# Splitting each expert's hidden columns 448 + 448 instead of 512 + 384 in a two-layer encoder kernel

## The chip, the core and the metric

The kernel runs on one core of a Trainium2 chip. The metric is the device time of one execution in microseconds (us). Two things are called kernel below: "before", which is profiled here, and "the changed kernel", which is the subject of the prediction.

## What is computed

The reference is a trunk of two pre-norm residual layers on 256 tokens of width 1024, in fp32. Each layer has a combined input projection, three attention branches, sigmoid gates and an output projection. Layer 0 then has a dense SwiGLU block. Layer 1 has eight SwiGLU experts of hidden width 3584, of which each token uses its best two. Only the experts matter here:

```python
def swiglu(h, w_gu, w_down):
    gu = h @ w_gu
    g, u = jnp.split(gu, 2, axis=-1)
    return (jax.nn.silu(g) * u) @ w_down

def moe_swiglu(h, w_router, w_gu, w_down):
    ...
    for e in range(N_EXPERTS):
        out = out + gates[:, e:e + 1] * swiglu(ht, w_gu[e], w_down[e])
```

Per expert, w_gu is 1024 x 7168 and w_down is 3584 x 1024, so one expert's weights are 44.04 MB, and each is read from memory once.

## The kernel before, in words

All instructions are written out by hand for the five engines, and each engine runs its own list in that order; semaphores tie the lists together. The router picks tokens first. Then the eight experts run one after another, each on up to 96 token slots (a loop for more slots exists in the code and is not entered with these inputs).

**How one expert's matmuls are tiled.** The 96 slots are three groups of 32 tokens. The 3584 hidden columns are cut into four streams of 896. TensorE's 128 output partitions hold four units of 32 rows at a time; a unit is one token group with one stream's columns (`units`, three calls give 12 units). A PSUM bank is 512 fp32 columns wide and a stream has 896, so the work goes in two parts. Before, part 0 is 512 columns of each stream and part 1 is 384 (`PART_CHUNKS`, `STREAM`). The function `up` runs gate part 0, up part 0, gate part 1, up part 1. Each of the four has eight weight tiles, one for 128 rows of the input width. A tile is used by 12 matmuls of the program (line L1694), and the trace records each fp32 matmul twice, so 24 records stand for a tile.

**Between up and down.** ScalarE takes the silu of the gate banks (L987) as soon as the last gate tile of a part is done; VectorE multiplies by the up banks (L1304) after the last up tile. TensorE transposes the product in chunks of 128 hidden columns (L1706, `act_transposes`), and VectorE copies the transposed chunks out (L1312, L1313). A stream has seven chunks: before, four lie in part 0 and three in part 1. The transposes of part 0 come after the third gate tile of part 1. Those of part 1 come after the second down tile.

**Down.** 28 chunks (four streams by seven) are multiplied by w_down (L1723): 16 tiles, 12 with two chunks and four with one (`DOWN`, made by `down_tiles`). The chunks of part 0 come first. After the fourth down tile TensorE transposes the next expert's tokens (L1652).

**Loads.** One queue, SyncE's, loads all weight tiles in the order of use into a ring of 16 slots. The 48 tiles of an expert are 32 of w_gu (L589) and 16 of w_down (L596). The load of tile j + 16 is issued when TensorE has finished tile j (semaphore `w_used`). TensorE waits for a tile's slot semaphore before the first matmul on it (`moe_tile`, `landed`). The same queue loads the next expert's tokens (L609) and stores the previous expert's result (L628, L629).

Of the kernel before, what the change touches and what calls it, by code (L numbers as in the profile page):

```python
# [10 lines left out]
ALU = mybir.AluOpType  # L11
ACT = mybir.ActivationFunctionType
# [53 lines left out]
PARTS = 2  # L66
Y_STREAM = D_MODEL // STREAMS
CHUNKS = EXPERT_DIM // STREAMS // P
PART_CHUNKS = (range(0, COLS // P), range(COLS // P, CHUNKS))
STREAM = [len(js) * P for js in PART_CHUNKS]  # L70
PART_COL = (0, STREAMS * STREAM[0])
# [87 lines left out]
def down_tiles():  # L159

    tiles = []
    for js in PART_CHUNKS:
        if len(js) % 2:
            tiles += [((s, js[-1]),) for s in range(STREAMS)]
        for j in js[:len(js) // 2 * 2:2]:
            tiles += [((s, j), (s, j + 1)) for s in range(STREAMS)]
    return tiles
# [29 lines left out]
def build(nc, x_in, norm_gains, w_in, qk_gains, na_rpb, w_branch, w_out, ffn_w_gu, ffn_w_down,  # L197
# [15 lines left out]
    with ExitStack() as ctx:  # L213
# [69 lines left out]
        def pair(hi, lo, n, inner):  # L283
# [12 lines left out]
                for v, js in zip((b_raw, a2_raw), PART_CHUNKS)]  # L296
        act_rows = [a2_raw[:, TILE - CHUNKS * P:], b2_raw[:, 0:CHUNKS * P], b2_raw[:, CHUNKS * P:2 * CHUNKS * P]]
# [31 lines left out]

        at = [STREAMS * len(PART_CHUNKS[0]) * SLOTS]  # L330

# [125 lines left out]

        def landed(item, j):

            return item * (16 * MOE_TILES // MOE_RING) + 16 * (dense_loads[moe_slot(j)] + j // MOE_RING + 1)  # L460

        def act_cols(b, part):
            return act_rows[b][:, part * STREAM[0]:part * STREAM[0] + STREAM[part]]

# [79 lines left out]
        def _(sp):  # L544
# [38 lines left out]
            def load_tile(j, e):  # L583
                kind, t, c = MOE[j]
                slot = moe_slot(j)
                if kind != "d":
                    col = PART_COL[t] + (EXPERT_DIM if kind == "u" else 0)
                    width = STREAMS * STREAM[t]
                    sp.dma_start(raw_slot[slot][:, 0:width], moe_w_gu[0, e][c * P:(c + 1) * P, col:col + width])\  # L589
                        .then_inc(slot_landed[slot], 16)  # L590
                    return
                n = len(DOWN[t])
                k, j = DOWN[t][0]
                part = 0 if j in PART_CHUNKS[0] else 1
                row = PART_COL[part] + k * STREAM[part] + (j - PART_CHUNKS[part][0]) * P
                sp.dma_start(raw_slot[slot][:, 0:n * D_MODEL].rearrange("p (c n) -> p c n", c=n),  # L596
                             moe_w_down[0, e][row:row + n * P, :].rearrange("(c p) n -> p c n", p=P)).then_inc(slot_landed[slot], 16)
# [1231 lines left out]
```

## Time and profile before

| what | value |
|---|---|
| three runs | 1549.71, 1550.83, 1550.96 us; median 1550.83 |
| the profiled execution | 1550.96 us |
| its span, first to last instruction | 1549.1 us |
| TensorE busy | 1504.8 us, 97% of the span |
| VectorE, ScalarE, GpSimd busy | 31%, 22%, 7% |
| moved by DMA | 468.84 MB, mean 303 GB/s |

The profiled execution is 1.9 us longer than its span; that part lies around the instructions. A time here is a time of this one execution. "Busy" for TensorE means that some matmul is in flight, with ends that are modelled. In the rows, L1694 and the like are lines of the kernel before. PE is TensorE, PEld its weight loads, DVE VectorE, ACT ScalarE, POOL GpSimd, SPq the sequencer of SyncE that issues DMAs. PEclk is the clock that TensorE was granted, 1.00 being 2.4 GHz.

### The profile page before, as it was taken

How to read it: one execution, taken by the hardware profiler on the slowest of the kernel's cores; microseconds unless marked ns; L12 is line 12 of the kernel's file. 1: busy time of each engine (PE TensorE's matmuls, PEld its weight loads, DVE VectorE, ACT ScalarE, POOL GpSimd, SP SyncE). 2: the span in 40 equal slices, each digit the busy share in tenths (PEclk: the TensorE clock that was granted, in tenths of full speed). 3: DMA queues.
4: the chain of work that ended last, by engine and by line, in shares of the span. 5: the costliest groups of instructions: out<-in, count | busy, mean ns of one | idle time of the engine just before them, and what ended most of it. 6: DMA issues, size and time to landing. Idle time of an engine off the chain costs nothing.

```text
span 1549.1 us, 33907 instructions
## 1 busy us (share of the span) xinstructions
PE 1504.8 (97%) x15785; PEld 942.2 (61%) x15785; DVE 476.8 (31%) x737; ACT 348.2 (22%) x509; POOL 101.1 (7%) x127
## 2 busy tenths in 40 slices
PE   6999999999999998899999999999999999999997
PEld 5888889999888887445335335336345345345344
DVE  4865685555678467110010010010010010010021
ACT  5445653333455564100000000000000000000000
POOL 5502000100121001200000000000000000000000
PEclk9999999999999999899999999999999999999998
DMA  9545356755554339799999999999999999999990
GB/s 300 192 152 132 129 176 208 242 190 191 163 191 138 122 121 389 291 349 413 418 372 414 402 387 415 390 395 417 386 403 418 388 400 419 378 409 418 400 359 30
DMA packets 145459, 468.84 MB, mean 303 GB/s; under 512 B 9888, under 2 KB 64352, under 8 KB 128928
## 3 DMA queue, kind: packets, MB, share of 16 engines
q1 hardware_dynamic: 142000, 456.44, 77.9%
q0 software_dynamic: 2176, 6.29, 1.7%
q10 hardware_dynamic: 1136, 3.87, 0.7%
q8 instruction: 126, 2.06, 0.5%
q14 instruction: 21, 0.17, 0.0%
HBM read 460.67 MB, written 9.05 MB: 303 GB/s over the span
## 4 chain that ended last, share of the span: by engine, by line
PE 91%; DVE 4%; DMA 1%; ACT 1%; issue 1%; POOL 1%; SPq 0%; ACTq 0%; POOLq 0%
PE bank L1694 37%; PE bank L1723 19%; PE bank L1394 10%; PE bank L1395 10%; PE bank L1396 10%; PE bank L1706 1%; DMA w_slot<-in_w_in 1%; DVE w_slot_lo L488 1%; PE bank L1444 1%; PE bank L1458 1%; PE bank L1429 1%; DVE neg_max L1127 0%; PE bank L1642 0%; PE bank L1652 0%; DVE soft_area L1114 0%
## 5 line engine op out<-in xcount | busy, mean ns | idle before, releaser
L1694 PE MATMUL bank<-w_slot,a 128*32 128x512 f32 (+1 forms) x5376 | 510.7, 539 | 0.7 <-ACT a L977 0.7
L1694 PEld LDWEIGHTS bank<-w_slot,a 128*32 128x32 f32 x5376 | 178.7, 110 | 322.3 <-issue 319.2
L488 DVE TENSOR_TENSOR w_slot_lo<-w_slot,w_hi_lo 128x2048 fp32r<-128x2048 f32 (+1 forms) x93 | 213.1, 2300 | 110.4 <-ACT w_hi_lo L481 109.5
L481 ACT CAST w_hi_lo<-w_slot 128x2048 fp32r<-128x2048 f32 (+1 forms) x93 | 173.9, 1877 | 126.1 <-PE bank L1396 114.8
L1723 PE MATMUL bank<-w_slot,b 128*32 128x256 f32 x3072 | 170.3, 379 | 0.0
L1304 DVE TENSOR_TENSOR a<-a,bank 128x512 f32<-128x512 f32 (+1 forms) x16 | 9.9, 621 | 518.3 <-PE bank L1694 518.3
L1723 PEld LDWEIGHTS bank<-w_slot,b 128*32 128x32 f32 x3072 | 98.3, 110 | 67.2 <-issue 4.4
L1394 PE MATMUL bank<-w_hi_lo,a_lo 128*128 128x512 f32 x312 | 124.1, 398 | 8.2 <-DVE a_lo L1033 3.3
L1394 PE MATMUL bank<-b_lo,w_hi_lo 128*128 128x256 f32 x448 | 127.3, 284 | 2.2 <-ACT gate_area L850 1.4
L1395 PE MATMUL bank<-b_lo,w_hi_lo 128*128 128x256 f32 x448 | 126.7, 283 | 0.0
L1396 PE MATMUL bank<-b_lo,w_slot_lo 128*128 128x256 f32 x448 | 126.7, 283 | 0.0
L1395 PE MATMUL bank<-w_slot_lo,a_lo 128*128 128x512 f32 x312 | 123.2, 395 | 0.0
L1396 PE MATMUL bank<-w_hi_lo,a_lo 128*128 128x512 f32 x312 | 122.8, 394 | 0.0
L1394 PE MATMUL bank<-a_lo,w_hi_lo 128*128 128x256 f32 x384 | 111.9, 291 | 2.2 <-DVE w_slot_lo L488 2.2
L987 ACT ACTIVATE a<-bank 128x512 f32<-128x512 f32 (+1 forms) x16 | 8.7, 544 | 452.4 <-PE bank L1694 452.4
L1395 PE MATMUL bank<-a_lo,w_hi_lo 128*128 128x256 f32 x384 | 108.5, 283 | 0.0
L1396 PE MATMUL bank<-a_lo,w_slot_lo 128*128 128x256 f32 x384 | 108.4, 282 | 0.0
L1394 PEld LDWEIGHTS bank<-b_lo,w_hi_lo 128*128 128x128 f32 x448 | 85.9, 192 | 3.4 <-ACT gate_area L850 1.8
L1395 PEld LDWEIGHTS bank<-b_lo,w_hi_lo 128*128 128x128 f32 x448 | 85.9, 192 | 0.5
L1396 PEld LDWEIGHTS bank<-b_lo,w_slot_lo 128*128 128x128 f32 x448 | 85.9, 192 | 0.0
L1723 PE MATMUL bank<-w_slot,a 128*32 128x256 f32 x1536 | 84.3, 379 | 0.0
L1394 PEld LDWEIGHTS bank<-a_lo,w_hi_lo 128*128 128x128 f32 x384 | 73.3, 191 | 11.3 <-issue 8.6
(191 smaller groups left out, 1327.1 us busy)
## 6 DMA issues: line engine op xcount, KB each, us to landing
w_slot<-in_moe_w_gu SPq DMA_DIRECT2D x112, 1024.0 KB, 11.6
w_slot<-in_moe_w_gu SPq DMA_DIRECT2D x112, 768.0 KB, 10.5
w_slot<-in_moe_w_down SPq DMA_DIRECT2D x80, 1024.0 KB, 10.3
w_slot<-in_w_in SPq DMA_DIRECT2D x44, 1024.0 KB, 5.1
w_slot<-in_ffn_w_gu SPq DMA_DIRECT2D x22, 1024.0 KB, 5.1
w_hi<-in_moe_w_gu SPq DMA_DIRECT2D x16, 1024.0 KB, 13.9
w_slot<-in_moe_w_down SPq DMA_DIRECT2D x32, 512.0 KB, 9.7
w_hi<-in_moe_w_down SPq DMA_DIRECT2D x16, 1024.0 KB, 11.0
```

What stands on the lines that cost most here:

```text
L481: nc.scalar.copy(hi_slot[n % HI_RING][:, 0:WIDTH[n]], raw[:, 0:WIDTH[n]]).then_inc(hi_ready, 1)
L488: eng.tensor_tensor(lo, raw, hi, ALU.subtract).then_inc(lo_ready, 1)
L1304: nc.vector.tensor_tensor(v, v, bank[3 + b][:, 0:STREAM[part]], ALU.mult).then_inc(act_ready, 1)
L1394: nc.tensor.matmul(place, lhs[0], rhs[0], start=first, stop=False)
L1395: nc.tensor.matmul(place, lhs[0], rhs[1], start=False, stop=False)
L1396: return nc.tensor.matmul(place, lhs[1], rhs[0], start=False, stop=last)
L1429: last = nc.tensor.matmul(score_bank(d, e)[:, b * SEQ:(b + 1) * SEQ], qkT[rows, qc, b * P:(b + 1) * P], qkT[rows, kc, :], start=True, stop ...
L1444: last = nc.tensor.transpose(prob_bank(v, k)[:, kc * SEQ + b * P:kc * SEQ + (b + 1) * P], soft(2 * v + e)[:, b, col:col + P], ident)
L1458: last = nc.tensor.matmul(pv_bank(v)[rows, 0:SEQ], v_sb[:, kc, vcol:vcol + HEAD], probT_of(v, g, e)[:, kc, :], start=g == 0 and kc == 0, s ...
L1694: last = nc.tensor.matmul(bank[first_bank + b][g * TOKENS:(g + 1) * TOKENS, 0:width], pickedT[:, c, i * TOKENS:(i + 1) * TOKENS], w[:, s * ...
L1706: last = nc.tensor.transpose(bank[3 + b][:, n * P:(n + 1) * P], act_rows[b][:, j * P:(j + 1) * P], ident)
L1723: last = nc.tensor.matmul(y_place(b)[g * TOKENS:(g + 1) * TOKENS, :], actT[part][:, k, j - PART_CHUNKS[part][0], i * TOKENS:(i + 1) * TOKENS],
```

## The change

The hidden columns of each stream are now split 448 + 448. All four runs of `up` have tiles of 128 x 1792 (896 KB), where before there were 16 tiles of 1024 KB and 16 of 768 KB. Since 448 is three and a half chunks, chunk 3 lies across the two parts. Part 0 now owns chunks 0 to 2 and part 1 owns chunks 3 to 6. So nine transposes come early and twelve late, where before it was twelve and nine; the two activation buffers change places to fit. The hidden columns are dealt out differently in memory order too, so the w_down rows of chunk 3 come from two places: each of its four one-chunk tiles is loaded by two DMAs of 64 partitions. The other down tiles hold two chunks: chunks 0 and 1 (or 4 and 5) of one stream, or chunk 2 (or 6) of two neighbouring streams. Down now has six two-chunk tiles, four one-chunk tiles and six two-chunk tiles; before it had eight, four and four. The number of matmuls is the same. `landed` now counts the additional DMAs.

```diff
--- before.py
+++ after.py
@@ -64,11 +64,12 @@
 TOKEN_GROUPS = SLOTS // TOKENS
 STREAMS = 4
 PARTS = 2
+STREAM = EXPERT_DIM // STREAMS // PARTS
+PART = STREAMS * STREAM
 Y_STREAM = D_MODEL // STREAMS
 CHUNKS = EXPERT_DIM // STREAMS // P
-PART_CHUNKS = (range(0, COLS // P), range(COLS // P, CHUNKS))
-STREAM = [len(js) * P for js in PART_CHUNKS]
-PART_COL = (0, STREAMS * STREAM[0])
+PART_CHUNKS = (range(0, STREAM // P), range(STREAM // P, CHUNKS))
+SPLIT_CHUNK = STREAM // P
 MOE_RING = 16
 SCATTER_BANKS = (3, 4, 5, 2)
 
@@ -159,11 +160,12 @@
 def down_tiles():
 
     tiles = []
-    for js in PART_CHUNKS:
-        if len(js) % 2:
-            tiles += [((s, js[-1]),) for s in range(STREAMS)]
-        for j in js[:len(js) // 2 * 2:2]:
-            tiles += [((s, j), (s, j + 1)) for s in range(STREAMS)]
+    for part, js in enumerate(PART_CHUNKS):
+        js = [j for j in js if j != SPLIT_CHUNK]
+        if part:
+            tiles += [((s, SPLIT_CHUNK),) for s in range(STREAMS)]
+        tiles += [((s, js[0]), (s, js[1])) for s in range(STREAMS)]
+        tiles += [((s, js[2]), (s + 1, js[2])) for s in range(0, STREAMS, 2)]
     return tiles
 
 
@@ -293,8 +295,8 @@
         pickedT = a_raw[:, D_MODEL:D_MODEL + DC * SLOTS].rearrange("p (c t) -> p c t", t=SLOTS)
         came = [a_raw[:, 0:D_MODEL], w_hi_raw[:, 2 * TILE:2 * TILE + D_MODEL], w_hi_raw[:, 2 * TILE + D_MODEL:], late[:, :]]
         actT = [v[:, 0:STREAMS * len(js) * SLOTS].rearrange("p (s j t) -> p s j t", s=STREAMS, j=len(js))
-                for v, js in zip((b_raw, a2_raw), PART_CHUNKS)]
-        act_rows = [a2_raw[:, TILE - CHUNKS * P:], b2_raw[:, 0:CHUNKS * P], b2_raw[:, CHUNKS * P:2 * CHUNKS * P]]
+                for v, js in zip((a2_raw, b_raw), PART_CHUNKS)]
+        act_rows = [a2_raw[:, TILE - PARTS * STREAM:], b2_raw[:, 0:PARTS * STREAM], b2_raw[:, PARTS * STREAM:2 * PARTS * STREAM]]
         qkT = qkT_area[:, :].rearrange("p (c t) -> p c t", t=SEQ)
         bias = bias_sb[:, :].rearrange("p (b h k) -> p b h k", b=BLOCKS, h=NA_HEADS)
         score_area, prob_area = [soft_area[:, i * 6 * SEQ:(i + 1) * 6 * SEQ] for i in range(2)]
@@ -327,7 +329,7 @@
         rope_cs = attn_cst[:, C_ROPE - C_BAND:C_ZERO - C_BAND].rearrange("p (r s b d) -> p r s b d", r=2, s=2, b=BLOCKS)
         ffn_act = [score_area[:, i * 512:(i + 1) * 512] for i in range(2)]
 
-        at = [STREAMS * len(PART_CHUNKS[0]) * SLOTS]
+        at = [STREAMS * len(PART_CHUNKS[1]) * SLOTS]
 
         def cut(n):
             at[0] += n
@@ -455,12 +457,16 @@
         def by_expert(rows):
             return rows[0:rows.shape[0] // ROWS * ROWS, :].rearrange("(e t) n -> e t n", t=ROWS)
 
+        def tile_dmas(j):
+            kind, t, _ = MOE[j]
+            return 2 if kind == "d" and len(DOWN[t]) == 1 else 1
+
         def landed(item, j):
 
-            return item * (16 * MOE_TILES // MOE_RING) + 16 * (dense_loads[moe_slot(j)] + j // MOE_RING + 1)
-
-        def act_cols(b, part):
-            return act_rows[b][:, part * STREAM[0]:part * STREAM[0] + STREAM[part]]
+            slot = moe_slot(j)
+            mine = [i for i in range(MOE_TILES) if moe_slot(i) == slot]
+            before = dense_loads[slot] + sum(tile_dmas(i) for i in mine if i <= j)
+            return item * (16 * sum(tile_dmas(i) for i in mine)) + 16 * before
 
         def y_place(b):
 
@@ -584,17 +590,24 @@
                 kind, t, c = MOE[j]
                 slot = moe_slot(j)
                 if kind != "d":
-                    col = PART_COL[t] + (EXPERT_DIM if kind == "u" else 0)
-                    width = STREAMS * STREAM[t]
-                    sp.dma_start(raw_slot[slot][:, 0:width], moe_w_gu[0, e][c * P:(c + 1) * P, col:col + width])\
+                    col = t * PART + (EXPERT_DIM if kind == "u" else 0)
+                    sp.dma_start(raw_slot[slot][:, 0:PART], moe_w_gu[0, e][c * P:(c + 1) * P, col:col + PART])\
                         .then_inc(slot_landed[slot], 16)
                     return
-                n = len(DOWN[t])
-                k, j = DOWN[t][0]
-                part = 0 if j in PART_CHUNKS[0] else 1
-                row = PART_COL[part] + k * STREAM[part] + (j - PART_CHUNKS[part][0]) * P
-                sp.dma_start(raw_slot[slot][:, 0:n * D_MODEL].rearrange("p (c n) -> p c n", c=n),
-                             moe_w_down[0, e][row:row + n * P, :].rearrange("(c p) n -> p c n", p=P)).then_inc(slot_landed[slot], 16)
+                w = moe_w_down[0, e].rearrange("(g r) n -> r g n", r=STREAM)
+                (s, k), *other = DOWN[t]
+                if not other:
+                    half = STREAM - SPLIT_CHUNK * P
+                    sp.dma_start(raw_slot[slot][0:half, 0:D_MODEL], w[STREAM - half:, s, :]).then_inc(slot_landed[slot], 16)
+                    sp.dma_start(raw_slot[slot][half:P, 0:D_MODEL], w[0:P - half, STREAMS + s, :]).then_inc(slot_landed[slot], 16)
+                    return
+                part, row = divmod(k * P, STREAM)
+                g = part * STREAMS + s
+                if other[0][0] == s:
+                    src = w[row:row + 2 * P, g, :].rearrange("(c p) n -> p c n", p=P)
+                else:
+                    src = w[row:row + P, g:g + 2, :]
+                sp.dma_start(raw_slot[slot].rearrange("p (c n) -> p c n", c=2), src).then_inc(slot_landed[slot], 16)
 
             def load_first(before, e):
 
@@ -984,7 +997,8 @@
                 for part in range(PARTS):
                     act.wait_ge(w_used, moe_used(item, MOE_PLACE[("g", part, DC - 1)]))
                     for b in range(TOKEN_GROUPS):
-                        nc.scalar.activation(act_cols(b, part), bank[b][:, 0:STREAM[part]], ACT.Silu).then_inc(silu_done, 1)
+                        nc.scalar.activation(act_rows[b][:, part * STREAM:(part + 1) * STREAM], bank[b][:, 0:STREAM],
+                                             ACT.Silu).then_inc(silu_done, 1)
                 if more:
                     act.wait_ge(w_used, moe_used(item, MOE_PLACE[("u", PARTS - 1, DC - 1)]))
                     picked_out(item + 1)
@@ -1300,8 +1314,8 @@
                     dve.wait_ge(w_used, moe_used(item, MOE_PLACE[("u", part, DC - 1)]))
                     for b in range(TOKEN_GROUPS):
                         dve.wait_ge(silu_done, item * (PARTS * TOKEN_GROUPS) + (part * TOKEN_GROUPS + b + 1))
-                        v = act_cols(b, part)
-                        nc.vector.tensor_tensor(v, v, bank[3 + b][:, 0:STREAM[part]], ALU.mult).then_inc(act_ready, 1)
+                        v = act_rows[b][:, part * STREAM:(part + 1) * STREAM]
+                        nc.vector.tensor_tensor(v, v, bank[3 + b][:, 0:STREAM], ALU.mult).then_inc(act_ready, 1)
 
                 def act_out(part):
 
@@ -1674,7 +1688,7 @@
 
                 def up(kind, part, after=None):
 
-                    first_bank, width = 3 * "gu".index(kind), STREAM[part]
+                    first_bank = 3 * "gu".index(kind)
                     for c in range(DC):
                         w = moe_tile(item, kind, part, c)
                         if kind == "g" and part == 0 and c == 0:
@@ -1691,9 +1705,9 @@
                             if kind == "g" and part == 0 and c == 0 and b == Y_ORDER[0] and first:
                                 pe.wait_ge(last_y_copied, item + 1)
                             for g, i, s in units(b):
-                                last = nc.tensor.matmul(bank[first_bank + b][g * TOKENS:(g + 1) * TOKENS, 0:width],
+                                last = nc.tensor.matmul(bank[first_bank + b][g * TOKENS:(g + 1) * TOKENS, 0:STREAM],
                                                         pickedT[:, c, i * TOKENS:(i + 1) * TOKENS],
-                                                        w[:, s * width:(s + 1) * width], start=c == 0, stop=c == DC - 1)
+                                                        w[:, s * STREAM:(s + 1) * STREAM], start=c == 0, stop=c == DC - 1)
                         last.then_inc(w_used, 1)
                         if after is not None and c == 2:
                             after()
@@ -1713,7 +1727,7 @@
                             pe.wait_ge(y_copied, item * 2 + 2)
                         pe.wait_ge(silu_done, (item + 1) * (PARTS * TOKEN_GROUPS))
                     part = 0 if DOWN[t][0][1] in PART_CHUNKS[0] else 1
-                    if part and DOWN[t - 1][0][1] in PART_CHUNKS[0]:
+                    if len(DOWN[t]) == 1 and DOWN[t][0][0] == 0:
                         pe.wait_ge(actT_ready, (item + 1) * (PARTS * TOKEN_GROUPS))
                     final = t == len(DOWN) - 1
                     for b in Y_ORDER:
```

On TensorE, one expert of before reads as follows, from its first gate tile to its last down tile. Names with w_slot and w_hi are ring slots, a and b on the right are the token or activation buffers, and cst is the identity used for transposes; the records count the program's matmuls.

```order
L1694 MATMUL bank<-w_slot,a 32x512 x168
L1694 MATMUL bank<-w_hi,a 32x512 x24
L1694 MATMUL bank<-w_slot,a 32x384 x36
L1706 MATMUL bank<-cst,a 128x128 x4
L1706 MATMUL bank<-cst,b 128x128 x8
L1694 MATMUL bank<-w_slot,a 32x384 x132
L1694 MATMUL bank<-w_hi,a 32x384 x24
L1723 MATMUL bank<-w_slot,b 32x256 x48
L1706 MATMUL bank<-cst,a 128x128 x3
L1706 MATMUL bank<-cst,b 128x128 x6
L1723 MATMUL bank<-w_slot,b 32x256 x48
```

The same place of the changed kernel on the same engine:

```order
L1708 MATMUL bank<-w_slot,a 32x448 x168
L1708 MATMUL bank<-w_hi,a 32x448 x24
L1708 MATMUL bank<-w_slot,a 32x448 x36
L1720 MATMUL bank<-cst,a 128x128 x3
L1720 MATMUL bank<-cst,b 128x128 x6
L1708 MATMUL bank<-w_slot,a 32x448 x132
L1708 MATMUL bank<-w_hi,a 32x448 x24
L1737 MATMUL bank<-w_slot,a 32x256 x48
L1720 MATMUL bank<-cst,a 128x128 x4
L1720 MATMUL bank<-cst,b 128x128 x8
L1737 MATMUL bank<-w_slot,a 32x256 x48
```

The places of the transposes and all counts of matmuls stay. The widths are level, and three transposes have moved from the first place to the second.

On SyncE's queue, the loads of w_gu part 1 and of w_down for one expert, before:

```order
L589 DMA w_slot<-in_moe_w_gu 128x1536 [waits w_used] x5
L589 DMA w_hi<-in_moe_w_gu 128x1536 [waits w_used] x2
L596 DMA w_slot<-in_moe_w_down 128x2x1024 [waits w_used] x8
L596 DMA w_slot<-in_moe_w_down 128x1024 [waits w_used] x4
L596 DMA w_slot<-in_moe_w_down 128x2x1024 [waits w_used] x2
L596 DMA w_hi<-in_moe_w_down 128x2x1024 [waits w_used] x2
```

And in the changed kernel (the pair L601, L602 stands four times; the first two pairs are shown):

```order
L594 DMA w_slot<-in_moe_w_gu 128x1792 [waits w_used] x5
L594 DMA w_hi<-in_moe_w_gu 128x1792 [waits w_used] x2
L610 DMA w_slot<-in_moe_w_down 128x2x1024 [waits w_used] x6
L601 DMA w_slot<-in_moe_w_down 64x1024 [waits w_used]
L602 DMA w_slot<-in_moe_w_down 64x1024
L601 DMA w_slot<-in_moe_w_down 64x1024 [waits w_used]
L602 DMA w_slot<-in_moe_w_down 64x1024
```

The one-chunk tiles come two tiles earlier, and each is two DMAs on half of the partitions behind one wait.

## Rows read from the trace of the kernel before

**Rows 1.** The page's head: span, busy time, and DMA in 40 slices.

```profile
span 1549.1 us, 33907 instructions
...
PE 1504.8 (97%) x15785; PEld 942.2 (61%) x15785; DVE 476.8 (31%) x737; ACT 348.2 (22%) x509; POOL 101.1 (7%) x127
...
DMA  9545356755554339799999999999999999999990
```

**Rows 2.** The chain that ended last, shares of the span by line.

```profile
PE bank L1694 37%; PE bank L1723 19%; PE bank L1394 10%; PE bank L1395 10%; PE bank L1396 10%; PE bank L1706 1%; DMA w_slot<-in_w_in 1%; DVE w_slot_lo L488 1%; PE bank L1444 1%; PE bank L1458 1%; PE bank L1429 1%; DVE neg_max L1127 0%; PE bank L1642 0%; PE bank L1652 0%; DVE soft_area L1114 0%
```

**Rows 3.** The chain in time: one expert, then the last down tiles (start, length, what).

```profile
747.70 47.01 PE bank L1694 x456
794.70 1.46 PE bank L1706 x12
796.16 25.29 PE bank L1694 x312
821.46 5.18 PE bank L1723 x96
826.64 1.14 PE bank L1706 x9
827.77 5.32 PE bank L1723 x96
833.09 0.81 PE bank L1652 x8
833.90 26.04 PE bank L1723 x480
...
1503.51 31.26 PE bank L1723 x576
```

**Rows 4.** Waits of TensorE from 635.2 to 1535 us (total, times, longest).

```profile
PE bank L1694 <- ACT a L977: 0.7, 1, 0.7
```

**Rows 5.** The page's DMA issues of the experts (KB each, us to landing).

```profile
w_slot<-in_moe_w_gu SPq DMA_DIRECT2D x112, 1024.0 KB, 11.6
w_slot<-in_moe_w_gu SPq DMA_DIRECT2D x112, 768.0 KB, 10.5
w_slot<-in_moe_w_down SPq DMA_DIRECT2D x80, 1024.0 KB, 10.3
...
w_slot<-in_moe_w_down SPq DMA_DIRECT2D x32, 512.0 KB, 9.7
```

**Rows 6.** Line L589 from 640 to 1500 us: issues (ns), and time to landing.

```profile
L589 SPq DMA_DIRECT2D w_slot<-in_moe_w_gu x209: 327/328/477, 640.7 to 1459.5; - x105
...
DMA to landing us min/median/max: 4.2/10.6/14.9
```

**Rows 7.** Busy time by stretch; the last three numbers: clock, DMA share, GB/s.

```profile
747.70:794.70 47.00, 47.00 (x457) 14.63 (x450) 2.31 (x4) 1.95 (x4) 0.00 (x0) 1.00 1.01 385
770.00:790.00 20.00, 20.00 (x195) 6.11 (x188) 1.03 (x2) 0.00 (x0) 0.00 (x0) 1.00 1.02 355
821.50:859.90 38.40, 38.40 (x693) 23.29 (x689) 3.17 (x9) 1.23 (x3) 0.00 (x0) 1.00 1.02 417
859.90:972.17 112.27, 112.27 (x1477) 49.44 (x1469) 7.56 (x19) 4.43 (x10) 0.00 (x0) 1.00 1.02 401
```

**Rows 8.** VectorE in time, same expert (start, length, what, idle before).

```profile
789.57 1.28 DVE L1304 TENSOR_TENSOR b<-b,bank 128x512 f32<-128x512 f32 x2
795.33 0.56 DVE L1312 COPY b<-bank 128x384 f32<-128x384 f32 x1 [4.48 <-PE bank L1706]
...
797.13 0.28 DVE L1313 COPY b<-bank 128x128 f32<-128x128 f32 x1
...
822.00 1.01 DVE L1304 TENSOR_TENSOR b<-b,bank 128x384 f32<-128x384 f32 x2
827.15 0.46 DVE L1312 COPY a<-bank 128x288 f32<-128x288 f32 x1 [4.14 <-PE bank L1706]
...
828.59 0.25 DVE L1313 COPY a<-bank 128x96 f32<-128x96 f32 x1
```

## The prediction, made before the changed kernel ran

> **What bounds the kernel now.** I read the page's head first: TensorE is busy for 1504.8 of 1549.1 us, the other engines for a third of the span at most [rows 1]. The DMA slices come next: from the sixteenth slice on the 16 DMA engines are at nine tenths or more, so in the second half two resources look full and the busy shares cannot say which one sets the time. The chain of waits says it: L1694 and L1723, the experts' up and down matmuls, are 37% and 19% of the span, and no transfer of expert weights is in the chain [rows 2]. In time order one expert is nothing but TensorE work, eight pieces end to end: 47.01 + 1.46 + 25.29 + 5.18 + 1.14 + 5.32 + 0.81 + 26.04 = 112.25 us [rows 3]. The list of TensorE's waits settles it: over 900 us of experts there is one wait, 0.7 us, for ScalarE, and none for a DMA [rows 4]. So the experts are bound by TensorE, with the DMA close behind, and the granted clock is 1.00, that is 2.4 GHz, in every stretch that I look at [rows 7].
>
> **The change, part by part.** For each expert:
>
> Up matmuls. There are 768 records before and after; 384 were 512 columns wide and 384 were 384 wide, now all are 448. The piece of 25.29 us holds 312 records of 384 columns, 81.1 ns each. The piece of 47.01 us holds all 384 records of 512 columns and 72 of 384: (47.01 - 72 x 0.0811) / 384 = 107.2 ns each. A down record, 256 columns, is 26.04 / 480 = 54.25 ns [rows 3]. Over 256, 384 and 512 columns the steps are 26.8 and 26.1 ns for 128 columns, nearly one line. A width of 448 is not in the trace. Its ends are the neighbours: 81.1 ns would give 62.3 us for 768 records, 10.0 us less than the 72.3 us of now, and 107.2 ns would give 82.3 us, 10.0 us more. The middle of the two neighbours is 94.15 ns, 768 x 94.15 ns = 72.3 us, so no change; the line from 256 to 512 columns gives 94.0 ns, 72.2 us, 0.1 us less per expert and 1.1 us less for eight. I take the middle, since three widths lie so near one line, and keep the 1.1 us for the range.
>
> Down matmuls and transposes. Down keeps 672 records of 256 columns (5.18 + 5.32 + 26.04 us). The transposes were 12 in 1.46 us and nine in 1.14 us, and are now nine and 12 [rows 3]. The sum is unchanged: 0.
>
> ScalarE and VectorE. Silu and product do the same columns in two equal parts, so the totals stay; what counts is whether each is done in time. The product of part 0 ended at 790.85 and TensorE's transposes began at 794.70, 3.85 us later [rows 3, 8]. The distance is three gate tiles: 3 x 24 x 81.1 ns = 5.8 us before and 3 x 24 x 94.15 ns = 6.8 us now, so this cover grows. The product of part 1 ended at 823.01, and its transposes began at 826.64, 3.6 us later [rows 3, 8]. The distance there is two down tiles and stays, while the products get longer: about 1.8 us for three where 1.5 us stood, which leaves 3.3 us. The copies after the late transposes now are the larger set: 2.1 us, from 795.33 to 797.41, against 1.7 us [rows 8]. Their results are needed after four further down tiles instead of six, 4 x 48 x 54.25 ns = 10.4 us. That hides 2.1 us with room. All of it costs 0; without cover it would be a few tenths of a us in each expert.
>
> Transfers, the ring. A slot is loaded again when its tile is done, and its next tile is used 15 tiles later. Tile times before: 24 x 107.2 ns = 2.57 us, 24 x 81.1 ns = 1.95 us, 2.60 us for two chunks and 1.30 us for one. The shortest way round was 15 tiles of 1.95 us, 29.2 us; the longest landing was 14.9 us [rows 6], so at least 14.3 us were to spare. Now an up tile is 2.26 us, and the shortest 15 tiles hold the four one-chunk tiles, six two-chunk tiles and five up tiles: 5.2 + 15.6 + 11.3 = 32.1 us. The cover at the same landing times is 17.2 us.
>
> Transfers, the rate. While w_down loads, before, 1.049 MB was asked for every 1.95 us, 539 GB/s, and the queue can do about 417 [rows 7]; the backlog then went back while TensorE was in the larger tiles. Now it is 0.918 MB in 2.26 us, 406 GB/s, for w_gu part 1, and 464 GB/s for two-chunk down tiles in six tiles running. The demand is more level. But TensorE never waited for the old peaks [rows 4], so levelling them gives back nothing. Over a whole expert 44.04 MB of weights and about 0.8 MB of tokens and results need 44.8 / 0.417 = 107.5 us of the 112.25, so 4.7 us are to spare if the new shapes move at the rate of the old ones.
>
> Two shapes are new. A row of a w_gu tile is 7168 bytes, between the 8192 and 6144 of before, and those tiles landed in 11.6 and 10.5 us [rows 5], in step with their size. The four one-chunk tiles are now eight DMAs of 256 KB on 64 partitions. No row shows such a DMA of weights, so I bound it: at the full rate, 0; at half the rate, 4 x 0.524 MB = 2.1 MB would take 10.0 instead of 5.0 us, 5.0 us more per expert. The Trainium skill speaks against this edit: "SBUF — State Buffer", section "Door 1: The DMA port swizzle (why [64,N] ≈ [32,N])", says that 64 neighbouring partitions reach only half of the ports, about half the bandwidth, and its section "Can I just issue two DMAs to hit both halves?" says that two such DMAs hardly help each other. By that rule the full half-rate bound holds; the spare 4.7 us per expert would be gone and the queue 0.3 us short. No row of before shows it. Even at that bound the shortage is 0.3 us x 7 experts = 2.1 us, which the ring's cover of 17.2 us takes up. So 0 either way.
>
> Issue. Four more DMAs per expert at 0.33 us [rows 6] are 1.3 us on a queue that otherwise issues one tile in about 2.3 us and waits for TensorE in between: 0. Start: the first 16 tiles are 2.1 MB lighter, about 5 us of transfer, but the first expert did not wait for them [rows 4]: 0. End: the last down tiles are 31.26 us for the same 576 records, and what follows them is untouched [rows 3]: 0.
>
> The sum is 0 on the profiled execution, 1550.96 us (span 1549.1 and 1.9 around it); the median of the three runs is 1550.83. I forecast 1550.8 us. For this case's own range I take 1.1 us down for the other line and 1.5 us for how the three runs scatter: 1549.0 to 1552.4. A change under 0.2%, 3.1 us, cannot be told from none here.
>
> **The rivals.**
>
> Slower, the DMA becomes the bound. Place: the waits in front of the up and down tiles. Price: if w_gu in rows of 7168 bytes moved only at the 355 GB/s of the slowest stretch, in which tiles of 768 KB were loading [rows 7], one expert would take 29.36 / 0.355 + 15.5 / 0.417 = 119.9 us of transfers, 7.6 us over TensorE's. Over seven experts this is 53 us, less the cover of 17: 36 us, so 1587 us. It decides from 112.25 us of transfers per expert. For it: the queue has only 4.7 us to spare, and the half-partition DMAs may take all of it. Against it: in that slow stretch the loads were held back by TensorE, one tile of 0.786 MB per 2.57 us, 306 GB/s plus the backlog, so 355 is no ceiling.
>
> Slower, width. If 448 columns cost what 512 cost, because the engine worked in steps of 128 columns, each expert grows by 10.0 us: 1631 us. Every width in the up and down rows is a multiple of 128, which leaves it possible. Against it: L1652's transposes, 96 columns wide, are 0.81 / 8 = 101 ns, those of 128 columns are 1.46 / 12 = 122 ns [rows 3].
>
> Faster, a smoother stream gives TensorE time back. If equal tiles and level transfers removed every small gap between pieces, such as 5.32 against 5.18 us for the same 96 records [rows 3], I can find at most 0.5 us per expert: 4 us, so 1546.8 us. Against it: between busy and less busy stretches of the DMA no piece changes, and TensorE is at 20.00 of 20 us in each [rows 7].
>
> The change does what it says as to sizes and order: the rows of the instruction lists show it. That it levels a demand which nothing waits for is my forecast.
>
> **How the numbers follow.** Forecast, no change: 0.89. DMA bound: 0.04. Steps of 128: 0.01. Smaller gaps: 0.06. Faster is therefore 0.06, slower 0.05 and the same 0.89. The rivals together hold less than 2 in 10, so the range is the forecast's own, opened a little to each side for unknown gaps at the part borders: 1548.8 to 1552.6.
>
> **What would show it.** The piece from the first gate tile to the third of part 1, 456 records, should be 456 x 94.15 ns = 42.9 us where it was 47.01. The next, 312 records, should be 29.4 us where it was 25.29. The expert should still take 112.2 us. TensorE should have no wait on a DMA among the experts, and the GB/s should be nearer to 400 throughout. A mean of a w_gu record other than 94 ns would make the width step wrong. Waits on w_slot, or landings above some 30 us, would make the ring step wrong. Landings of the 64-partition tiles tell the rate of half the partitions. If the time moves by over 3 us with all of these as said, then a gap that I have not seen was in the way.

## The result and the profile after

The changed kernel took 1603.5 us (median of four runs, 1598.4 to 1606.9) against 1550.9 us. The ratio is 1.0343, with a 95% interval of 1.0306 to 1.0382: 52.7 us slower, where no change was forecast. The page's head and the chain, to be read against [rows 1, 2]:

```profile
span 1603.6 us, 33939 instructions
...
PE 1517.4 (95%) x15785; PEld 934.5 (58%) x15785; DVE 476.8 (30%) x737; ACT 348.3 (22%) x509; POOL 102.2 (6%) x127
...
GB/s 291 203 141 119 151 178 237 210 184 184 164 199 113 109 259 273 397 350 417 394 336 417 386 321 417 382 301 417 385 287 417 394 285 405 388 308 403 418 328 126
...
PE bank L1708 28%; PE bank L1737 11%; PE bank L1408 10%; DMA w_slot<-in_moe_w_down 10%; PE bank L1410 9%; PE bank L1409 9%; DMA w_slot<-in_moe_w_gu 8%; DMA w_hi<-in_moe_w_down 1%; DMA w_slot<-in_w_in 1%; DVE w_slot_lo L494 1%; PE bank L1458 1%; PE bank L1472 1%; PE bank L1443 1%; PE bank L1720 1%; DVE neg_max L1141 0%
...
w_slot<-in_moe_w_gu SPq DMA_DIRECT2D x224, 896.0 KB, 21.7
w_slot<-in_moe_w_down SPq DMA_DIRECT2D x80, 1024.0 KB, 24.9
...
w_slot<-in_moe_w_down SPq DMA_DIRECT2D x64, 256.0 KB, 13.4
```

The GB/s row of before, in 40 slices as well:

```profile
GB/s 300 192 152 132 129 176 208 242 190 191 163 191 138 122 121 389 291 349 413 418 372 414 402 387 415 390 395 417 386 403 418 388 400 419 378 409 418 400 359 30
```

Transfers of expert weights, absent from the chain before, are now some 19% of it. The GB/s row falls to about 300 once per expert, where that of before stays at 372 or more from the twenty-first slice to the last but two. The landings of the w_gu tiles and the two-chunk tiles have gone from 10 to 12 us [rows 5] to 22 to 25 us. TensorE is busy for 12.6 us more and idle for 41.9 us more. Its waits for transfers from 600 us to the end (total, times, longest), where before none was waited for [rows 4]:

```profile
PE bank L1737 <- DMA w_slot<-in_moe_w_down: 32.3, 31, 3.7
PE bank L1708 <- DMA w_slot<-in_moe_w_gu: 6.3, 12, 1.1
PE bank L1737 <- DMA w_hi<-in_moe_w_down: 1.1, 1, 1.1
```

The loss is not spread evenly. These are the stretches from one expert's first gate matmul to the next one's, for experts 2 to 6 (the last three numbers are clock, DMA share and GB/s):

```profile
747.10:859.40 112.30, 112.30 (x1477) 49.51 (x1473) 7.55 (x19) 4.43 (x10) 0.00 (x0) 1.00 1.02 380
859.40:971.60 112.20, 112.20 (x1477) 49.33 (x1473) 7.55 (x19) 4.43 (x10) 0.00 (x0) 1.00 1.02 371
971.60:1092.70 121.10, 114.92 (x1476) 49.01 (x1471) 7.55 (x19) 4.43 (x10) 0.00 (x0) 0.99 1.02 367
1092.70:1218.30 125.60, 115.98 (x1477) 48.87 (x1473) 7.55 (x19) 4.44 (x10) 0.00 (x0) 0.99 1.02 366
1218.30:1342.20 123.90, 116.60 (x1473) 49.09 (x1469) 7.55 (x19) 4.44 (x10) 0.00 (x0) 0.97 1.00 363
```

Experts 2 and 3 take the 112.2 us of before [rows 7], although their transfers already move at 380 and 371 GB/s where 401 stood. The fourth to the seventh take 121.1, 125.6, 123.9 and 123.6 us, and from the eighth expert's first matmul to the end of the span it is 9.6 us more than before. So transfers fall behind from the start, and the ring hides it for three experts. The time to landing of the two-chunk down tiles (line L610) shows the backlog grow, for the windows 640 to 740, 750 to 850, 860 to 960 and 972 to 1080 us:

```profile
DMA to landing us min/median/max: 10.5/13.4/14.8
...
DMA to landing us min/median/max: 15.7/20.6/22.4
...
DMA to landing us min/median/max: 21.5/24.3/29.2
...
DMA to landing us min/median/max: 20.9/27.2/30.1
```

The place where time is lost in the second expert: 796 to 810 us, just before the one-chunk tiles move, and 810 to 828 us, when they are on the way. TensorE is busy throughout both. The third line is the same patch in the third expert.

```profile
796.00:810.00 14.00, 14.00 (x152) 4.81 (x148) 0.00 (x0) 1.42 (x3) 0.00 (x0) 1.00 1.02 408
810.00:828.00 18.00, 18.00 (x240) 8.38 (x236) 3.16 (x8) 0.00 (x0) 0.00 (x0) 1.00 1.04 246
926.00:950.00 24.00, 24.00 (x370) 12.94 (x366) 3.76 (x9) 0.86 (x2) 0.00 (x0) 1.00 1.03 260
```

In 18 us at 246 GB/s the DMA moves what takes 10.9 us at 408: 7.1 us lost. In the third expert 24 x (1 - 260/408) = 8.7 us are lost: the patch is longer there, with more transfers queued. In 18 us at 246 GB/s 4.4 MB move, twice the 2.1 MB of the four one-chunk tiles, so whole tiles queued near them are slowed too. The halves' landings in the second expert are odd as well. These are the lower halves (line L601), the upper ones (L602), and the whole tile issued 2.3 us before the first of them (L610):

```profile
DMA to landing us min/median/max: 13.6/13.7/13.8
...
DMA to landing us min/median/max: 20.7/20.9/20.9
...
DMA to landing us min/median/max: 21.7/21.7/21.7
```

The first lower half landed at 814.1 us and that whole tile at 819.9 us. So one part of the DMA's work had run several us ahead of another.

### The profile page after: what moved, and what is told of

Its sections match the earlier page's. It is cut to its first block, busy times and chain, and to the rows that moved or that the text cites. A ratio compares the mean times of both kernels' runs of the same rounds, so it can differ in the third digit from the quotient of the medians.

```text
span 1603.6 us, 33939 instructions
## 1 busy us (share of the span) xinstructions
PE 1517.4 (95%) x15785; PEld 934.5 (58%) x15785; DVE 476.8 (30%) x737; ACT 348.3 (22%) x509; POOL 102.2 (6%) x127
## 4 chain that ended last, share of the span: by engine, by line
PE 72%; DMA 20%; DVE 4%; SPq 1%; ACT 1%; issue 1%; POOL 1%; ACTq 0%; POOLq 0%
PE bank L1708 28%; PE bank L1737 11%; PE bank L1408 10%; DMA w_slot<-in_moe_w_down 10%; PE bank L1410 9%; PE bank L1409 9%; DMA w_slot<-in_moe_w_gu 8%; DMA w_hi<-in_moe_w_down 1%; DMA w_slot<-in_w_in 1%; DVE w_slot_lo L494 1%; PE bank L1458 1%; PE bank L1472 1%; PE bank L1443 1%; PE bank L1720 1%; DVE neg_max L1141 0%
## 5 line engine op out<-in xcount | busy, mean ns | idle before, releaser
L1708 PE MATMUL bank<-w_slot,a 128*32 128x448 f32 x5376 | 513.1, 539 | 7.0 <-DMA w_slot<-in_moe_w_gu 6.3
L1708 PEld LDWEIGHTS bank<-w_slot,a 128*32 128x32 f32 x5376 | 175.7, 110 | 332.6 <-issue 300.3
L1318 DVE TENSOR_TENSOR a<-a,bank 128x448 f32<-128x448 f32 x16 | 9.9, 621 | 519.3 <-PE bank L1708 519.3
L1737 PE MATMUL bank<-w_slot,a 128*32 128x256 f32 x2304 | 137.8, 392 | 23.6 <-DMA w_slot<-in_moe_w_down 23.0
L1737 PE MATMUL bank<-w_slot,b 128*32 128x256 f32 x2304 | 129.2, 380 | 9.3 <-DMA w_slot<-in_moe_w_down 9.3
L1408 PE MATMUL bank<-w_hi_lo,a_lo 128*128 128x512 f32 x312 | 123.6, 396 | 9.6 <-DVE a_lo L1047 4.3
L1737 PEld LDWEIGHTS bank<-w_slot,a 128*32 128x32 f32 x2304 | 73.3, 113 | 83.8 <-DMA w_slot<-in_moe_w_down 35.1
L1737 PEld LDWEIGHTS bank<-w_slot,b 128*32 128x32 f32 x2304 | 73.0, 110 | 64.4 <-DMA w_slot<-in_moe_w_down 18.3
L1000 ACT ACTIVATE a<-bank 128x448 f32<-128x448 f32 x16 | 8.7, 544 | 436.1 <-PE bank L1708 436.1
## 6 DMA issues: line engine op xcount, KB each, us to landing
w_slot<-in_moe_w_down SPq DMA_DIRECT2D x64, 256.0 KB, 13.4
```

The source lines that it names most:

```text
L1318: nc.vector.tensor_tensor(v, v, bank[3 + b][:, 0:STREAM], ALU.mult).then_inc(act_ready, 1)
L1408: nc.tensor.matmul(place, lhs[0], rhs[0], start=first, stop=False)
L1708: last = nc.tensor.matmul(bank[first_bank + b][g * TOKENS:(g + 1) * TOKENS, 0:STREAM], pickedT[:, c, i * TOKENS:(i + 1) * TOKENS], w[:, s ...
L1737: last = nc.tensor.matmul(y_place(b)[g * TOKENS:(g + 1) * TOKENS, :], actT[part][:, k, j - PART_CHUNKS[part][0], i * TOKENS:(i + 1) * TOKENS],
```

## Experiments: what in the change is slow

The first question was which new shape costs: the eight DMAs on half of the partitions, or the rest (rows of 7168 bytes, tiles that pair two streams, the level demand). All ratios below are against the kernel before, on the same chip as the run. The medians of before on these chips lie between 1550.9 and 1555.8 us, so times of runs on different chips are compared by their ratios. In the cuts of code the calls that count landings (`.then_inc`) and the edits to that count are left out, and "..." marks other lines left out.

**The one-chunk tiles whole, everything else as changed.**

```diff
-  sp.dma_start(raw_slot[slot][0:half, 0:D_MODEL], w[STREAM - half:, s, :])
-  sp.dma_start(raw_slot[slot][half:P, 0:D_MODEL], w[0:P - half, STREAMS + s, :])
+  sp.dma_start(raw_slot[slot][:, 0:D_MODEL], w[STREAM - P:, s, :])
```

> The changed kernel, but each one-chunk tile of w_down is loaded by one DMA of 128 partitions, from 128 neighbouring rows. Half of those rows are not the ones that chunk 3 needs, so this part of the product is computed from other weights; bytes, matmuls and order are as in the changed kernel. Theory 1 (the two DMAs of 64 neighbouring partitions are what is slow): the stretch at about 240 GB/s behind them goes and the time falls back to that of before, 1548 to 1554 us. Theory 2 (the rest of the change costs: rows of 7168 bytes, two-chunk tiles of two streams, the level demand): it stays near 1603 us.

Measured: 1555.4 us, ratio 1.0006 (0.999 to 1.0023). The whole loss is gone. The rows of 7168 bytes, the paired streams and the level split cost nothing that can be measured.

**The halves alone, in the kernel before.** Its one-chunk tiles are rows in one piece, so halving them changes only the DMAs:

```diff
+  ...
+  for h in range(2):
+      sp.dma_start(raw_slot[slot][h * 64:(h + 1) * 64, 0:D_MODEL],
+                   moe_w_down[0, e][row + h * 64:row + (h + 1) * 64, :])
```

> The kernel before with one edit: each of the four one-chunk tiles of w_down per expert is loaded by two DMAs, partitions 0 to 63 and 64 to 127; all else stays 512 + 384. Theory 1 (half of the partitions): the four tiles and those behind them drop to about 240 GB/s for some 17 us, 7 us more transfer per expert, more than the 3 to 5 us to spare: 1575 to 1610 us. Theory 2 (rows, stream pairs, level demand): no change, 1549 to 1553 us.

Measured: 1605.2 us, ratio 1.0338 (1.0302 to 1.0375), the ratio of the change itself. The edit alone, without the level split, makes the loss.

**Why halves are slow: which 64 partitions.** The same number of DMAs of the same 256 KB on 64 partitions, but even and odd. The edit is shown against the run with halves:

```diff
-      sp.dma_start(raw_slot[slot][h * 64:(h + 1) * 64, 0:D_MODEL],
-                   moe_w_down[0, e][row + h * 64:row + (h + 1) * 64, :])
+      sp.dma_start(raw_slot[slot][h:P:2, 0:D_MODEL],
+                   moe_w_down[0, e][row:row + P, :].rearrange("(i h) n -> i h n", h=2)[:, h, :])
```

> The kernel before, the four one-chunk tiles loaded by two DMAs of 64 partitions each, but the first takes the even partitions and the second the odd ones. Size and count of the DMAs are those of the run with the halves 0 to 63 and 64 to 127. Theory 1a (what is slow is that 64 neighbouring partitions reach only half of the write ports): full rate, 1549 to 1553 us. Theory 3 (64 partitions, or small DMAs, or more of them, cost as such): as slow as the neighbouring halves, above 1575 us.

Measured: 1555.2 us, ratio 1.0017 (0.9997 to 1.0037). The stretch from 808 to 843 us holds the slow patch of the second expert in all of these runs (with the halves that expert begins 4.2 us later than before's, and the patch lies at 820 to 836 us). Here it is for before, for the neighbouring halves, and for even and odd, in this order:

```profile
808.00:843.00 35.00, 35.00 (x549) 18.57 (x545) 3.17 (x9) 0.86 (x2) 0.00 (x0) 1.00 1.02 412
```

```profile
808.00:843.00 35.00, 35.00 (x525) 17.74 (x521) 3.16 (x9) 2.12 (x5) 0.00 (x0) 1.00 1.03 335
```

```profile
808.00:843.00 35.00, 35.00 (x546) 18.49 (x542) 3.17 (x9) 0.86 (x2) 0.00 (x0) 1.00 1.02 412
```

Even and odd partitions run at the full 412 GB/s and neighbouring halves at 335. So neither the size of a DMA, nor its 64 partitions, nor the number of DMAs is slow; it matters which partitions they are. The rule of the Trainium skill, "SBUF — State Buffer", section "Door 1: The DMA port swizzle (why [64,N] ≈ [32,N])", that neighbouring halves reach half of the ports each, agrees with this: 335 against 412 GB/s. No trace here shows the ports themselves.

**A second check on size and number:** two DMAs of 128 partitions by 512 columns for each one-chunk tile.

> The kernel before, each one-chunk tile loaded by two DMAs of 128 partitions by 512 columns: the same count and size (256 KB) of DMAs as with halves of the partitions, rows of 2 KB instead of 4 KB. Port theory: full rate but for the shorter rows, 1549 to 1560 us, no patch below 380 GB/s. Theory 3 (small DMAs or more of them): a patch as with the halves, about 1600 us.

Measured: 1552.6 us, ratio 0.9994 (0.9974 to 1.0014). Its stretch from 810 to 828 us, where before moves 408 GB/s:

```profile
810.00:828.00 18.00, 18.00 (x228) 7.28 (x224) 0.00 (x0) 1.25 (x3) 0.00 (x0) 1.00 1.03 402
```

**The change with even and odd partitions.** Chunk 3's two groups of 64 hidden columns are interleaved, so the kernel still computes the whole product:

```diff
-  sp.dma_start(raw_slot[slot][0:half, 0:D_MODEL], w[STREAM - half:, s, :])
-  sp.dma_start(raw_slot[slot][half:P, 0:D_MODEL], w[0:P - half, STREAMS + s, :])
+  sp.dma_start(raw_slot[slot][0:P:2, 0:D_MODEL], w[STREAM - half:, s, :])
+  sp.dma_start(raw_slot[slot][1:P:2, 0:D_MODEL], w[0:P - half, STREAMS + s, :])
   ...
```

In the part left out, ScalarE and VectorE write the columns of chunk 3 from part 0 to places 384, 386 and so on, and those from part 1 to 385, 387 and so on.

> The changed kernel with the hidden columns of chunk 3 interleaved: the 64 of part 0 go to the even partitions and the 64 of part 1 to the odd ones, so each one-chunk tile is loaded by an even and an odd DMA of 64 partitions. ScalarE and VectorE write their part of the activations in two pieces instead of one, about 1 us more per part, hidden. Theory 1a (ports): the time of before, 1548 to 1555 us. Theory 3 (64 partitions or the count of DMAs): near 1603 us.

Measured: 1551.0 us, ratio 0.998 (0.9959 to 1.0002). The change is mended by one choice of partitions. The rows that the two DMAs read from memory are those of the changed kernel, only the partitions that they write differ, so the places read are not the cause. As the interval left open whether the level split gains anything, it was timed again in more executions:

> The changed kernel with even and odd partitions instead of the two neighbouring halves, timed again in five rounds, since its first ratio, 0.998 with an interval of 0.9959 to 1.0002, leaves open whether the level split is worth anything. TensorE bound (my theory: the experts take 112.2 us each in both): 0.999 to 1.001. Rival, the level stream gives TensorE something back: 0.997 to 0.998.

Measured: 1551.7 us, ratio 0.9994 (0.9978 to 1.0011). The level split is worth nothing that these executions can show.

## Experiments: how the loss comes to 52 us

**Dose.** Two, then one of the four tiles in neighbouring halves (the condition on the stream, `k < 2` and `k < 1`, is the only edit):

> The kernel before with two of the four one-chunk tiles per expert loaded as partitions 0 to 63 and 64 to 127, the other two whole. Theory A (each halved tile costs its own extra transfer time): in a quiet stretch four cost 7.1 us (246 instead of 408 GB/s over 18 us), so two cost about 3.6 us per expert, 25 us over seven; the ring takes up to some 17 us of it: 1555 to 1572 us. Theory B (a burst of half-partition DMAs costs a fixed time, by putting the 16 DMA engines out of step, however many there are): near the 1605 us of all four.

> The kernel before with one of the four one-chunk tiles per expert in two halves of neighbouring partitions. Theory A (each its own cost, about 1.8 us): 12 us of additional transfer over seven experts, all of it inside the cover of the ring: 1549 to 1556 us, no wait of TensorE for a transfer. Theory B (fixed cost per burst): near 1605 us.

Measured: 1578.3 us, ratio 1.0134 (1.0107 to 1.0161), with two; 1564.9 us, ratio 1.0064 (1.0039 to 1.0089), with one. Both lie above what theory A allowed, and far from theory B's 1605. Even with one tile TensorE waits for transfers for 4.1 us in the profiled execution, where theory A had no wait. The same stretch, with two and then with one:

```profile
808.00:843.00 35.00, 35.00 (x513) 17.34 (x509) 3.17 (x9) 2.12 (x5) 0.00 (x0) 1.00 1.03 341
```

```profile
808.00:843.00 35.00, 35.00 (x545) 18.28 (x540) 3.17 (x9) 1.30 (x4) 0.00 (x0) 1.00 1.03 373
```

Against 412 GB/s, one halved tile loses 35 x (1 - 373/412) = 3.3 us, two lose 6.0 us and four, at 335 GB/s, 6.5 us. A tile is 0.524 MB, 1.3 us at full rate; half the rate would lose 1.3 us. So one tile costs more than twice its own half rate, and four cost less than four times one. Something of the loss lies on other tiles around it. In the third expert one, two and four cost 3.2, 5.9 and 7.3 us (338, 289 and 261 GB/s over 18, 20 and 20 us, against 410). The times go further apart than that, by 0.6, 1.3 and 3.4%, as the ring hides much of a small shortage and less of a large one.

**Spread.** All four halved, with whole two-chunk tiles between them:

```diff
-    return tiles
+    return tiles[:8] + [t for pair in zip(tiles[8:12], tiles[12:]) for t in pair]
```

> The kernel before with all four one-chunk tiles in neighbouring halves, and with the order of the second half of the down tiles changed so that a whole two-chunk tile stands between any two of them. Theory A (cost per tile): as the four in a row, 1600 to 1610 us. Theory B (cost per burst, as the DMA engines get out of step and take time to fall in again): four bursts instead of one, clearly slower, above 1625 us. If engines fall in again quickly and tiles in a row hinder each other, faster than 1600 us.

Measured: 1627.7 us, ratio 1.0459 (1.0426 to 1.0491): by the ratios 19 us worse than the four in a row. The stretch is one long patch now:

```profile
826.00:871.00 45.00, 43.05 (x741) 26.22 (x737) 3.17 (x9) 1.23 (x3) 0.00 (x0) 1.00 1.03 302
```

Before has 412 to 418 GB/s there, so 45 x (1 - 302/412) = 12.0 us or a little more are lost, nearly four times the 3.3 us of one. Each burst of halves has a cost of its own beside the cost per tile, as theory B has it in part. That the 16 DMA engines get out of step is what I suspect. The landings above fit it: in the changed kernel the upper half of a tile landed 7 to 8 us after the lower one, where with even and odd partitions the second landed 2.1 to 2.2 us after the first. But no run shows the engines one by one, so it is not shown.

**The tokens' load.** It moves 96 partitions, in before as well:

```diff
-  sp.dma_start(picked, by_expert(picked_rows)[e + 1][0:SLOTS, :])
+  if e + 1 < EXPERTS - 1:
+      sp.dma_start(a_raw[:, 0:D_MODEL], picked_rows[(e + 1) * ROWS:(e + 1) * ROWS + P, :])
```

> The changed kernel; the load of the next expert's tokens takes 128 partitions (32 rows more than are used) instead of 96, for all experts but the last. Before and after, the stretch around this load runs at about 300 GB/s for 8 us (293 and 304), which I had read as loads held back by TensorE. Theory 1a (any transfer that does not spread evenly over the ports slows all others): the patch goes, some 2 us less transfer per expert, and since the changed kernel is bound by transfers from the fourth expert on: 8 to 15 us faster than 1603, 1588 to 1596 us. Rival (the patch is the tokens' own traffic or the state of the ring): no change, 1600 to 1607 us.

Measured: 1586.2 us, ratio 1.0198 (1.0174 to 1.0221). By the ratios this is some 22 us less than the changed kernel, clearly more than the 8 to 15 us expected. The stretch in which this load moves, 776 to 784 us, in the changed kernel and then with 128 partitions:

```profile
776.00:784.00 8.00, 8.00 (x92) 2.79 (x88) 0.56 (x2) 0.00 (x0) 0.00 (x0) 1.00 1.02 304
```

```profile
776.00:784.00 8.00, 8.00 (x88) 2.73 (x84) 0.11 (x1) 0.00 (x0) 0.00 (x0) 1.00 1.02 417
```

So 96 partitions cost 8 x (1 - 304/417) = 2.2 us in this expert, and before has this patch too (293 GB/s). There it is hidden, as no transfer is waited for [rows 4]. The last run takes the patch out of the mended kernel:

> The same, and the tokens' load on 128 instead of 96 partitions. The transfers lose their two slow patches; TensorE waits for none of them already. My theory: 0.999 to 1.001, nothing gained over the kernel before. Rival: transfers that were slow at the wrong time cost something in some executions, then below 0.998.

Measured: 1553.0 us, ratio 0.9996 (0.9981 to 1.0011). Once TensorE is the bound again, a smoother stream of transfers is worth nothing. No version here beats the kernel before by more than its uncertainty.

## Why the prediction failed

**What held.** The granted clock and the waits of before were read rightly: TensorE bound the experts. (Two readings were a little off and change nothing: the seventeenth slice of the DMA row stands at seven tenths, and 44.8 MB at 417 GB/s are 107.4 us.) The width step came out to the tenth: 42.84 and 29.45 us were measured for the 456 and 312 records, where 42.9 and 29.4 stood. Down matmuls and transposes take as long as before, and no wait for ScalarE or VectorE came in. One expert of the mended kernel, in time order, shows all of it; compare [rows 3]:

```profile
751.38 42.84 PE bank L1718 x456
794.22 1.13 PE bank L1730 x9
795.36 29.45 PE bank L1718 x312
824.81 5.18 PE bank L1747 x96
829.99 1.46 PE bank L1730 x12
831.45 5.32 PE bank L1747 x96
836.77 0.81 PE bank L1676 x8
837.58 26.04 PE bank L1747 x480
```

**The step that failed is the transfers' rate,** in three terms of it.

First, the spare time per expert. I had 4.7 us, from 44.8 MB at 417 GB/s, a rate read in the one stretch without a slow patch [rows 7]. The 14.7 MB of w_down move at 408 GB/s, the other 30.1 MB at 417, which takes 36.0 + 72.2 = 108.2 us, and the tokens' load takes 2.2 us more: 110.4 us, against TensorE's 112.25. So 1.8 us were to spare. The bytes say much the same: the second expert of the changed kernel moved 380 GB/s for 112.3 us where before moves 401 [rows 7]. It fell behind by 5.9 us, while its halves lost 7.1, so the spare took 1.2 us of them. I read 355 GB/s in the stretch from 770 to 790 us [rows 7] as loads held back by TensorE. In the changed kernel the same stretch went from 374 to 419 GB/s when the tokens' load took 128 partitions, so there a slow load was the cause; before itself was not run so. Its DMA share tells the two apart, though by little. In the first expert of before, where tiles land in 4 to 7 us and the queue runs short, 328 GB/s go with a share of 0.97; from 770 to 790 us it was 1.02:

```profile
640.00:660.00 20.00, 20.00 (x192) 7.30 (x188) 0.00 (x0) 1.58 (x3) 0.00 (x0) 1.00 0.97 328
```

Second, the price of the halves. I took half the rate as the upper end, 5.0 us per expert. It is 7.1 us in the second expert and 8.7 in the third. That neighbouring halves are slow, as the rule that I cited says, the runs bear out. The end of the range that I put on it was too low, since I priced the four tiles alone and whole tiles around them are slowed as well.

Third, what a lasting shortage does. With a shortage of 0.3 us per expert I let the ring absorb all. The real shortage was 5.9 us in the second expert and 112.2 x (1 - 371/401) = 8.4 us in the third, 14.3 us in both, and the ring holds it for three experts. By the landings of the down tiles TensorE begins to wait when they reach 27 to 30 us, 14 to 15 us above those of the first expert: near the cover of 17 us that I had.

The sum with the measured terms: 108.2 + 2.2 + 7.1 = 117.5 us for the second expert, 5.3 us over TensorE's 112.2, against the 5.9 us above. The later experts take 121 to 126 us. There both patches are longer, as these stretches of the fifth expert show:

```profile
1132.00:1152.00 20.00, 19.23 (x201) 6.42 (x193) 1.68 (x6) 1.42 (x3) 0.00 (x0) 1.00 1.02 355
1160.00:1204.00 44.00, 37.78 (x557) 19.36 (x556) 3.76 (x9) 0.86 (x2) 0.00 (x0) 0.96 1.01 298
```

The first loses 20 x (1 - 355/417) = 3.0 us and the second 44 x (1 - 298/408) = 11.9 us. With 108.2 + 3.0 + 11.9 = 123.1 us the late experts are nearly accounted for: this one took 125.6 us, and the fourth to the seventh take 123.6 us on average. The five experts from the fourth on are thus longer than before's by 8.9, 13.4, 11.7, 11.4 and 9.6 us, 55 us in all, against the 54.5 us between the two spans. Why a patch is longer with a backlog behind it stays open.

**The rival that came true** is the first: the DMA becomes the bound, at the place named and from the point named, transfers over 112.25 us per expert. Its mechanism was wrong. I hung its price, 36 us, on rows of 7168 bytes, which move at full rate (417 to 418 GB/s in the best slices above), and gave it 4 in 100. The halves, one of two shapes that no row of before showed, were dismissed because their bound and the spare, each a little off in the same direction, seemed to cancel, though that rival's own text says that they may take all of the spare. The range left out everything above 1552.6 us on the strength of that.

## What to carry to other kernels

Where a queue is 95% full or more, a term that "the spare takes up" has to be worked out against the slowest patches of the queue, not its best stretch. In these traces low GB/s with a DMA share of 1.01 to 1.04 went with slow transfers, and with a share of 0.97 with a queue that ran short; as the two lie so near, the time to landing should be read beside them. On a queue as full as this one a DMA on half of the partitions should take every second one, or all of them with fewer columns, not one neighbouring half. A deep ring turns a steady shortage into a loss that starts late: compare the landing times of the first and the second round, not only whether the consumer waits.

## What the runs showed of the hardware

Eight 256 KB DMAs per expert on partitions 0 to 63 and 64 to 127 lowered the whole stream to 246 GB/s for 18 us, where with the same bytes on even and odd partitions it moved at 408 to 412. A single halved tile cost 3.3 us, two and a half times what half a rate would make. Four apart cost about 12 us where four in a row cost 6.5. In the changed kernel the lower half of a tile landed before a whole tile issued earlier, and 7 to 8 us before its upper half. A load of only 384 KB on 96 partitions held the stream at 304 GB/s for 8 us; on 128 partitions, with a third more bytes, it was not to be seen. The granted clock stood at half (1.2 GHz) from 1193 to 1195 us, after TensorE, starved, had been busy for 0.8 of the 3 us from 1188 to 1191. The kernel before with halves lost as much with a mean clock of 1.00 from 971 us on, so the loss does not hang on the clock.
